# Hymba-style block on eight cores: the first chunk of x fetched in quarters and the first weight tile in halves

## The edit

The first chunk of x comes in four transfers of two k blocks each (256 KB), each with a semaphore of its own, and unit 0's weights in two of 256 KB. The order in the queue becomes x blocks 0-1, weights 0-3, x blocks 2-3, weights 4-7, x blocks 4-5, x blocks 6-7, unit 1. Four transfers become seven, with the same bytes; a partition's contiguous piece goes from 4 KB to 2 KB in the six of them. VectorE waits for each pair of blocks, TensorE for the first half of the weights at the start and for the second half ahead of block 4. ScalarE still squares in two halves, and waits for two transfers ahead of each.

```diff
--- before.py
+++ after.py
@@ -307,6 +307,7 @@
 
     vec_in, cst_in, pos_in, wdt_in, xe_in, out_stored = (sem(n) for n in ("vec_in", "cst_in", "pos_in", "wdt_in", "xe_in", "out_stored"))
     x_in = [sem(f"x_in{n}") for n in range(NCHUNK + 1)]
+    x_pair, w_front = [sem(f"x_pair{n}") for n in range(4)], sem("w_front")
     gain_in, wdt_scaled = sem("gain_in"), sem("wdt_scaled")
     raw_in = [sem(f"raw_in{n}") for n in range(SLOTS)]
     w_hi_done, w_lo_done, used, split_used, taken = (sem(n) for n in ("w_hi_done", "w_lo_done", "used", "split_used", "taken"))
@@ -384,9 +385,16 @@
                     for to, at in ((head, head + RH), (head + RH, head)):
                         sp.dma_start(dst[to:to + RH], src[at:at + RH]).then_inc(landed, 16)
 
-            for h in range(2):
-                sp.dma_start(x_first[:, k_half[h]], x_d[chunk(0), :, k_half[h]]).then_inc(x_in[h], 16)
-                unit(h)
+            def x_quarter(n):
+                sp.dma_start(x_first[:, 2 * n:2 * n + 2], x_d[chunk(0), :, 2 * n:2 * n + 2]).then_inc(x_pair[n], 16)
+
+            x_quarter(0)
+            sp.dma_start(raw[0][:, 0:D // 2], w_d[0, :, 0:D // 2]).then_inc(w_front, 16)
+            x_quarter(1)
+            sp.dma_start(raw[0][:, D // 2:], w_d[0, :, D // 2:]).then_inc(raw_in[0], 16)
+            x_quarter(2)
+            x_quarter(3)
+            unit(1)
             sp.dma_start(vec[:, NK:], vec_d[:, NK:]).then_inc(vec_in, 16)
             unit(2)
             sp.dma_start(posi[:, :], pos_d).then_inc(pos_in, 16)
@@ -429,7 +437,11 @@
                 if i >= 2:
                     act.wait_ge(x_summed, i - 1)
                 for h in range(2):
-                    act.wait_ge(x_in[i + 1 if i else h], 16)
+                    if i:
+                        act.wait_ge(x_in[i + 1], 16)
+                    else:
+                        act.wait_ge(x_pair[2 * h], 16)
+                        act.wait_ge(x_pair[2 * h + 1], 16)
                     src = x_sb[:, chunk(i), k_half[h]] if i else x_first[:, k_half[h]]
                     nc.scalar.activation(x_sq[i % 2][:, k_half[h]], src, ACT.Square).then_inc(x_squared, 1)
 
@@ -741,8 +753,8 @@
 
                 dve.wait_ge(gain_in, 16)
                 for k in range(NK):
-                    if k % 4 == 0:
-                        dve.wait_ge(x_in[k // 4], 16)
+                    if k % 2 == 0:
+                        dve.wait_ge(x_pair[k // 2], 16)
                     nc.vector.tensor_scalar(x_sb[:, chunk(0), k], x_first[:, k], one("g_mix", k), None, ALU.mult).then_inc(x_scaled, 1)
 
             def halve_x(i):
@@ -1176,8 +1188,13 @@
             def project(u, ps, tokens, ready=None):
 
                 s = slot(u)
-                wait_raw(pe, u)
+                if u:
+                    wait_raw(pe, u)
+                else:
+                    pe.wait_ge(w_front, 16)
                 for k in range(NK):
+                    if u == 0 and k == NK // 2:
+                        wait_raw(pe, u)
                     if ready is not None:
                         pe.wait_ge(ready, k + 1)
                     ins = mm(ps, raw[s][:, k * P:(k + 1) * P], tokens(k), start=k == 0, stop=k == NK - 1)
```

## What the kernel has to compute

```python
h = rmsnorm(x, norm_mix)
z, xbc, dt_raw, q, k, v = split(h @ w_in)          # one combined projection
xbc = silu(causal_dwconv(xbc, conv_w, conv_b))     # width 4
y = ssd_chunked(xs, dt, a, bs, cs) + d_skip * xs
ssm_out = rmsnorm(y * silu(z), ssm_norm)
attn_out = band_attention_with_sinks(rope(rmsnorm(q)), rope(rmsnorm(k)), v, sinks)
x = x + concat([ssm_out, attn_out]) @ w_out
h2 = rmsnorm(x, norm_ffn)
gate, val = split(h2 @ w_ffn_in)
gate = causal_dwconv(gate, ffn_conv_w, ffn_conv_b) # width 3
x = x + (silu(gate) * val) @ w_ffn_out
```

## Baseline

| what | value |
|---|---|
| time, median of 3 runs | 391.58 us (371.33 to 391.79) |
| the profiled execution's own time | 369.6 us |
| span of its slowest core | 368.0 us |
| spans of its eight cores | 366.0 to 368.0 us |
| mean granted TensorE clock, by core | 0.998 to 1.000 |
| TensorE (PE) busy | 357.8 us, 97% of the span |
| VectorE (DVE) busy | 255.0 us, 69% |
| ScalarE (ACT) busy | 191.6 us, 52% |
| read from HBM over the span | 65.31 MB, 179 GB/s |
| weight tiles (`raw<-w`) | 114 transfers of 512 KB, median 8.0 us from issue to landing |

### One profiled run, no edit

How to read it: one execution, slowest core, us unless ns; L and a number is a source line. 1 busy time by engine, 2 the same in 40 slices (tenths; PEclk the granted TensorE clock), 3 DMA queues, 4 the chain that set the end, 5 groups by cost and what they waited for, 6 DMA issues and landing times.

```text
span 368.0 us, 7153 instructions; the slowest of 8 cores (366.0 to 368.0 us)
## 1 busy us (share of the span) xinstructions
PE 357.8 (97%) x2305; PEld 309.6 (84%) x2305; DVE 255.0 (69%) x459; ACT 191.6 (52%) x325; POOL 45.2 (12%) x55
## 2 busy tenths in 40 slices
PE   6899999999999999999999999999999999999995
PEld 5798978888887878887888999999888888889983
DVE  1789698887947957495766743147557888788785
ACT  2356472534443543485254363427657666666653
POOL 1000035000027302030302020303000000000000
PEclk9999999999999999999999999999999999999999
DMA  6999995101101010101100899999999999999001
GB/s 156 279 322 339 327 333 185 58 2 57 59 0 43 17 60 0 58 3 58 59 0 2 242 305 345 331 354 323 289 308 282 295 324 322 339 330 331 35 1 59
DMA packets 18452, 66.51 MB, mean 181 GB/s; under 512 B 2224, under 2 KB 2608, under 8 KB 18032
## 3 DMA queue, kind: packets, MB, share of 16 engines
q1 hardware_dynamic: 18272, 66.05, 55.2%
q10 hardware_dynamic: 144, 0.00, 0.0%
HBM read 65.31 MB, written 0.52 MB: 179 GB/s over the span
## 4 chain that ended last, share of the span: by engine, by line
PE 77%; DMA 7%; ACT 6%; issue 4%; DVE 3%; DVEq 0%; SPq 0%; ACTq 0%; POOLq 0%
PE ps_proj L1354 31%; PE ps_proj L1183 20%; PE ps_proj L1461 7%; PE ps_attn L1490 5%; DMA raw<-w 5%; ACT w_hi L426 4%; PE ps_turn L1379 3%; DMA x_first<-x 3%; PE ps_turn L1365 2%; DVE w_lo L738 1%; PE ps_attn L1403 1%; PE ps_proj L1273 1%; PE ps_proj L1296 1%; PE ps_attn L1405 1%; PE ps_proj L1281 1%
## 5 line engine op out<-in xcount | busy, mean ns | idle before, releaser
L1354 PE MATMUL ps_proj<-hT,w_hi 128*128 128x512 f32 x320 | 79.7, 401 | 0.0
L738 DVE TENSOR_TENSOR w_lo<-raw,w_hi 128x1024 fp32r<-128x1024 f32 x54 | 66.4, 1229 | 8.5 <-ACT w_hi L426 5.8
L1354 PEld LDWEIGHTS ps_proj<-hT,w_hi 128*128 128x128 f32 x320 | 58.9, 189 | 13.6 <-issue 0.6
L426 ACT ACTIVATE w_hi<-raw 128x1024 fp32r<-128x1024 f32 x54 | 56.5, 1045 | 3.7 <-DMA raw<-w 3.5
L1183 PEld LDWEIGHTS ps_proj<-h,raw 128*128 128x128 f32 x352 | 42.5, 190 | 1.9 <-issue 0.3
L1183 PE MATMUL ps_proj<-h,raw 128*128 128x130 f32 x352 | 43.0, 275 | 0.1
L921 DVE SCALAR_TENSOR_TENSOR conv<-pre,vec_sb,conv 128x1024 f32<-128x1024 f32 x30 | 40.6, 1352 | 3.2 <-ACT conv L488 1.0
L1354 PE MATMUL ps_proj<-hT,w_lo 128*128 128x512 f32 x160 | 40.7, 396 | 0.0
L1354 PEld LDWEIGHTS ps_proj<-hT,w_lo 128*128 128x128 f32 x160 | 30.1, 188 | 7.3
L1183 PE MATMUL ps_proj<-x_sb,raw 128*128 128x136 f32 (+2 forms) x224 | 33.7, 309 | 2.3 <-DVE x_sb L746 2.0
L1183 PEld LDWEIGHTS ps_proj<-x_sb,raw 128*128 128x128 f32 x224 | 30.8, 190 | 5.5 <-issue 3.9
(11 more groups left out here) (228 smaller groups left out, 546.1 us busy)
## 6 DMA issues: line engine op xcount, KB each, us to landing
raw<-w SPq DMA_DIRECT2D x114, 512.0 KB, 8.0
x_sb<-x SPq DMA_DIRECT2D x3, 1024.0 KB, 17.0
x_first<-x SPq DMA_DIRECT2D x2, 512.0 KB, 7.9
x_own<-x_ext SPq DMA_DIRECT2D x1, 520.0 KB, 5.9
out<-o SPq DMA_DIRECT2D x2, 256.0 KB, 2.2
cst_sb<-cst SPq DMA_DIRECT2D x1, 395.0 KB, 14.0
vec_sb<-vec SPq DMA_DIRECT2D x1, 145.0 KB, 10.3
qswap<-qraw SPq DMA_DIRECT2D x4, 34.0 KB
```

What stands on the lines that cost most here:

```text
L426: nc.scalar.activation(w_hi[buf(n)][:, :], raw[slot(SPLIT[n])][:, :], ACT.Copy).then_inc(w_hi_done, 1)
L738: nc.vector.tensor_tensor(w_lo[buf(n)][:, :], raw[slot(SPLIT[n])][:, :], w_hi[buf(n)][:, :].bitcast(F32), ALU.subtract).then_inc(w_lo_done, 1)
L1354: ins = mm(pa[:, n, :], weights[wt][:, k * P:(k + 1) * P], hT[:, k, part_, n * 512:(n + 1) * 512], start=k == 0 and wt == "hi" and part_ = ...
```

## Forecast, written ahead of the run

It took the landing of x's second half, then TensorE busy for 97% of the span, as the bound. A gain of 0.45 us less 0.3 us of later issue gave -0.15 us on 391.58: 391.4 us, range 369.5 to 392.8 us.

## On the chip

The edit cost 1.1% of the run time.

The changed kernel took 1.0106 times the time of the one before (95% interval 1.0087 to 1.0125): it is slower by 1.1%, some 3.9 us of 370. The profiled execution took 374.4 us, its slowest core had a span of 372.9 us, against 369.6 and 368.0 us before. (In some executions of either kernel two or more cores of a die show a mean granted clock of 0.81 to 0.97 and the time is 390 us or more; the ratios leave those executions out and the counts by core leave those dies out, so the medians over eight executions each, 374.2 us after and 391.3 us before, can't be set against each other.)

The account below looks back on a forecast made before the run.

Parts of the forecast that it names:

- no change (-0.15 us): First 13 us: gain of 0.45 us and cost of 0.3 us sum to -0.15 us; within 2% had chance 0.94.
- the cuts were priced by their issue alone: SyncE's queue: three more issues of about 0.4 us each, two ahead of x's last quarter; the bytes don't come sooner.
- The part on the later issue: Transfers ahead of x's last quarter: most of 0.8 us of later issue hides in the bandwidth queue, 0.3 us counted.
- The gain of 0.45 us: Unit 0 on TensorE: two matmuls of 0.23 us each, done ahead of the last landing instead of behind it.
- the weights were there in time: Windows behind the start: 64 matmuls ran in 10.72 us without a noted wait, so no later wait was counted.
- The slower side: x's second landing: 2 KB pieces move slower than 4 KB; doubling its 9.99 us gives 401.6 us; slower by over 2%: 0.03.

## Review

### Why the prediction was wrong

**The outcome and its cause.** The prediction was no change (-0.15 us). Measured was a time 1.0106 times that of before (1.0087 to 1.0125), about 3.9 us longer. The main cause is twofold, and both parts sit in the first 23 us: with x's first chunk in quarters and the first weight tile (unit 0) in halves the last of x landed 1.9 us later and the next weight tile (unit 1) 2.1 us later on average over the cores, and on four cores where they came late TensorE's granted clock fell to half. On the slowest core unit 1's first matmul started at 16.47 us; before, on the slowest core then, four k blocks of unit 0 were left at 12.54 us, and a k block is two matmul records in the trace, so it was through at about 12.54 + 8 x 0.226 = 14.35 us. That is 2.1 us from late data. The 16 records of unit 1 took 6.64 us at the low clock and 3.69 us on a core that kept its clock: 2.95 us more. The sum, 5.1 us, is the delay of the wide stage (54.34 against 49.20 us), and the spans differ by 4.9 us.

**The step that failed first: the cuts were priced by their issue alone.** The prediction reasoned that the same 1.5 MB must land before x's last quarter is there, so all that the cuts add is the time of more issues on SyncE, of which 0.3 us would show. The cutting of the full transfers itself thus stood at nothing. It cost 1.9 us on average and 2.7 us from the worst core to the worst core (14.7 against 12.0 us). Quartering x with the weights whole made 1.4 us of it, halving the weights alone 0.3 us, cutting only x's first or second half 0.1 and 0.6 us, and 2 KB pieces in uncut transfers 0.3 us. Each is from one execution, and 0.3 us can't be told from nothing.

The part on the later issue held, though it was counted too small: not two but three of the added issues stand ahead of the last quarter, which went out 2.1 us later on the slowest core (4.11 against 1.96 us) and not 0.8. With three small transfers put ahead of x's second half and the full transfers uncut, that half was issued 1.4 us later or more and landed at 11.10 us, against 10.96 us, so the later issue did hide.

**What the lateness consists of.** By 12 us a core had moved 2.43 MB on average before and 2.15 MB after, so part is a lower rate. At the landing of x's last transfer, which needs 1.5 MB of its queue, 2.12 MB had been moved before and 2.38 MB after, so more of what was queued behind had gone ahead of it. At about 0.29 MB per us, an estimate from the rates of 246 to 350 GB/s on core 7 between 12 and 24 us, each is about 1 us. Core 7 shows the low rate: from 10 to 12 us it moved 262 GB/s before and 137 GB/s after, with the DMA engines at busy shares of 0.94 and 0.89. So they were not short of packets but moved them slowly. Before, then after:

```profile
10.00:12.00 2.00, 1.29 (x6) 0.79 (x5) 0.36 (x2) 0.37 (x1) 0.00 (x0) 1.00 0.94 262
```

```profile
10.00:12.00 2.00, 1.66 (x7) 1.20 (x8) 0.75 (x3) 0.56 (x1) 0.00 (x0) 1.00 0.89 137
```

Why cut transfers do this stays open: neither three more transfers of 8 KB nor the smaller pieces alone give it, and no view shows the 16 DMA engines one by one.

**The step that was left out: the clock.** No term of the prediction had TensorE's clock, as it was at 1.00 in the first stage of the profiled execution before. After the change the granted clock fell to 0.50, 1.2 of 2.4 GHz, on four cores of eight, among waits of TensorE of which the longest were 1.5 to 3.1 us. The low level lasted until 22 us or so on the slowest core. Late data don't bring it each time: core 2 of the same execution waited 2.77 us in one piece, started unit 1 at 16.20 us, kept its clock and had a span of 370.5 us, where core 7 started it at 16.47 us and had 372.9. That this is a cost of its own was shown by filling the waits with matmuls whose result nobody uses: the data came as late (unit 1 at 16.06 us on one core), the 16 records took 3.69 us again, that core's span was 370.0 us and not 372.9, and the ratio fell from 1.0106 to 1.0044 (1.0017 to 1.0070). Of the 3.9 us some 2.3 us thus came back through the clock, net of what the filling cost. Cores with a mean clock of 0.996 or less were 26 of 56 with the change, 1 of 76 with the waits filled and 7 of 152 before. The two levels agree with the Trainium skill, "TensorE: Matmul & The Clock Gate", section "What's actually happening", which gives 1.2 GHz and 2.4 GHz as the two states of the array.

**The gain of 0.45 us, for two blocks done ahead of the last landing.** It was mis-sized, since one k block of this fp32 product is two records (the trace before has 8 for four blocks), so two blocks are four records of 0.226 us, 0.9 us. And on the slowest core it could not be had: behind the last quarter TensorE was through after 1.10 us and then waited 0.77 us for unit 1. The prediction took it that the weights were there in time. They were, with little to spare: before, unit 1 landed at 13.8 us on the slowest core and was needed at 14.35 us, so some 0.5 us of slack, and it came 2.1 us later on average. A gain of blocks done early ends where the next tile's landing begins.

**The slower side.** The prediction named pieces of 2 KB moving more slowly as the way to a slower kernel, with a doubled landing and 10 us. The kernel did come out slower and the landing later, but by 1.9 us, and pieces of 2 KB without the cuts gave 0.3 us. A small version of a later landing, which is what came, had no term in the sum. That the median of 374.2 us lies inside the predicted range of 369.5 to 392.8 us says nothing for the mechanism, as that range was made wide to hold both times seen before, 371.33 and near 391.7 us.

**One core for eight.** The sum was read from one core's rows. The time is that of the slowest of eight, and the change widened their spread: spans of 366.7 to 372.9 us against 366.0 to 368.0. Core 0 took 366.7 us, against 366.8 before, and had its last quarter at 10.9 us. On such a core no change came, as forecast.

**The size of transfers.** The Trainium skill, "DMA: Bandwidth & Descriptors", section "Rules for kernel authors", asks for 128 partitions and at least 1 MiB in a transfer for full bandwidth. The cuts went from 512 KB to 256 KB, and the traces agree with the direction: 2.43 MB down to 2.15 MB in the first 12 us. Both sizes lie below that 1 MiB.

### What to carry to other kernels

Cutting the first transfers so that work can start on parts of them pays only if the last part and the next tile come no later; look at the slack of the next tile (some 0.5 us here) before counting the gain, and read the landings on all cores, since the slowest one sets the time. Where TensorE runs on data as they land, short bursts with waits between them can cost more through the clock (2.95 us for 16 records here) than the late data themselves (2.1 us). A later issue behind small transfers was absorbed by the queue; cutting full transfers was not.

### What was not expected of the hardware

- Issue time was no guide to landing time: issued 1.4 us later or more behind three transfers of 8 KB, x's second half landed within 0.2 us of before (11.10 against 10.96 us).
- The costs of the cuts did not seem to add: 0.1 us for x's first half, 0.6 us for its second, 0.3 us for the weights, and 1.9 us for all three, with up to 0.3 us of doubt in each.
- The length of TensorE's longest wait did not decide whether its clock fell: it fell among waits of 1.51, 1.30 and 0.62 us on core 4 and stayed up over one of 2.77 us on core 2.
- Transfers of 64 partitions with 4 KB pieces had moved 2.05 MB by 12 us, against 2.43 MB for those of 128 partitions, and took about 0.6 us to issue in place of 0.4 us.
